# One-core transformer kernel: index heads and top-key search moved up among the mixer's projections

## Chip, cores and metric

The program runs on one core of a Trainium2 chip (trn2). The metric is device time in microseconds (us) for one launch: the median of the runs of a kernel. Lower is better.

## What is computed

The reference is two stacks of two layers on 256 latent tokens of width 1024. The first stack (differential attention, then neighbourhood attention, each with an MLP) is untouched. In each layer of the second stack a gated FFN is followed by a "hybrid mixer", a cross attention and a second FFN. The change is inside the mixer, which runs twice (layers 0 and 1):

```python
def hybrid_mixer(h, positions, w_in, ...):
    proj = h @ w_in          # fox q,k,v | forget | dsa q,k,v | idx_q | idx_k | idx_w | sb q,k,v | gates
    o_fox = fox_attention(fq, fk, fv, log_f)                   # 6 heads, cumulative forget gates
    dq, dk, q_idx, k_idx = [apply_rope(t, positions) ...]       # rotations
    w_idx = idx_w * 8 ** -0.5 * 64 ** -0.5
    o_dsa = dsa_sparse_attention(dq, dk, dv, q_idx, k_idx, w_idx, topk=64)   # 5 heads
    o_sb = stick_breaking_attention(sq, sk, sv)                # 5 heads
    merged = g0 * (o_fox @ w_fox) + g1 * (o_dsa @ w_dsa) + g2 * (o_sb @ w_sb)
    return merged @ w_out

# inside dsa_sparse_attention, for each block of 128 queries
head_scores = relu(einsum('bqhd,bkd->bqhk', qib, k_idx))        # 8 index heads
score = einsum('bqhk,bqh->bqk', head_scores, wb)                # weighted sum over the heads
_, idx = top_k(where(causal, score, -inf), topk)                # the 64 best keys of each query
```

## The kernel before

The program is written by hand for each engine, with semaphores between them. TensorE's (PE's) order in the mixer is a fixed sequence of **blocks**: a block is the work that one slot of weights feeds. Each weight matrix is multiplied in three passes of reduced-precision halves (`passes`: low times high, high times low, high times high), so a block of 256 columns is 48 matmuls in two output groups.

The weights' way: SP's DMA queue fills `ring` (RING = 3 slots) in the order of `second_weights`; ScalarE's `prepare` (L1487) copies a slot rounded into `Wh`, in two halves; VectorE's `prepare` (L1993) subtracts it from the slot into `Wl`; PE waits for both halves (`split_slot`). `Wh` and `Wl` have SPLIT = 2 slots, so ScalarE can prepare block p only once PE has finished block p - 2, and SP loads block p once block p - 3 has been split. Every engine runs its own list strictly in order.

PSUM is taken from two pools of four banks each, in rotation: pool A (tiles `pa`) holds projections, index heads, gates and transposed probabilities and is emptied by ScalarE; pool V (`pv`) holds rotations, scores and attention outputs and is emptied by VectorE. A group takes the next bank and first waits until that bank's last content has been read (`pool.taken`), whoever is to read it.

An **index head** is one small matmul of `index` on PE into a bank of pool A (128x128 for the first 128 queries, t = 0; 128x256 for the rest, t = 1), a Relu of ScalarE into `TMP` (L1785), and one multiply-add into `score` on VectorE (L2458, L2460). There are 16 of them, in groups: four, four (t = 0), four, two, two (t = 1). A **rotation** is one matmul on PE (`rotate`) and three VectorE operations. The **search** (`search`) does 8 rounds of MAX8 and MATCH_REPLACE8 over the scores of each t, then two closing operations; a round is L2401 and L2402.

Before the change the order of blocks is: fox q, k (3 blocks), fox v (2), sparse q, k (3), sparse v (2), index q (2), index k (1), stick q, k (3), stick v (2), then gates. Rotations follow from the index k block on. The first index group stands behind the last stick q, k block, two more behind stick v, the last two in the first two steps of the attention loop. That loop (`attention`) has per step a score matmul, a gate tile (24 matmuls; two make a block), transposes T and an output; VectorE masks the scores, and once ScalarE has taken the exponential it scales the probabilities, for which PE's T waits. The search for both t is spread over steps 0 to 11 of this loop, on VectorE (`beside`).

Of the kernel before, what the change touches and what calls it, by code (L numbers as in the profile page):

```python
# [25 lines left out]
ALU = mybir.AluOpType  # L26
# [3 lines left out]
P = 128  # L30
D = 1024
KT = D // P
S = 256
# [223 lines left out]
TURNS = ((0, 3), (3, 6), (6, 9), (9, 11))  # L257
# [11 lines left out]


def search_part(i):


    if i < 4:
        return 0, i, 4
    return (1, i - 4, 8) if i < STICK_FROM else None
# [29 lines left out]
def program(nc, I, out):  # L306
    ctx = ExitStack()
    with ctx:
# [106 lines left out]
        FK, cum = G[:, GATE_TILES - N_FOX:, :], RQ[:, 0, 0:S]  # L415
# [201 lines left out]
        def second_weights(l):  # L617
            ffn_weights(I["ffn1_w_gu_2"][l], I["ffn1_w_down_2"][l])
            w = I["w_in_2"][l]
            by_columns(w, O_FOX, 2 * FOX_W)  # L620
            halves_of_rows(w, 2 * FOX_W, FOX_W + N_FOX)
            for o in (O_DSA, O_SB):
                columns(w, o, 256)
                if o == O_DSA:
                    dsa = w[:, o:o + 3 * DSA_W].rearrange("(t p) n -> p t n", p=P)
                    iw = w[:, O_IW:O_IW + N_IDX].rearrange("(t p) n -> p t n", p=P)
                    block_of(KT, P + LAST_Q, (0, KT, 0, HEAD, WHOLE, dsa[:, :, 256:256 + HEAD]),
                             (0, KT, HEAD, N_IDX, WHOLE, iw),
                             (0, KT, LAST_Q, P, WHOLE, dsa[:, :, 256 + HEAD:256 + HEAD + P]))
                else:  # L630
                    columns(w, o + 256, 192)
                columns(w, o + 448, 256)
                halves_of_rows(w, o + 2 * DSA_W, DSA_W)
                if o == O_DSA:
                    by_columns(w, O_IQ, O_IK)
                    ik = w[:, O_IK:O_IK + HEAD].rearrange("(t p) n -> p t n", p=P)
                    block_of(KT, P, *[(0, KT, c, HEAD, WHOLE, ik) for c in (0, HEAD)])
# [119 lines left out]
        def _(pe):  # L757
# [492 lines left out]
            def section_pairs(tag):  # L1250

                for j, (offsets, wide) in enumerate((((0, P), (P, P)), ((0, LAST_Q), (LAST_Q, P)), ((0, P), (P, P)))):
                    linear(A, (tag, "qk"), 2 * j, offsets, hx, S, wide=wide)

# [8 lines left out]
            def mixer(l):  # L1263
                pe.wait_ge(const_late, 16)
                norm(("mix", l), LAT)
                for n in range(3):
                    linear(A, ("fqk", l), 2 * n, (0, P), hx, S, n == 0)
                section_values(("fv", l), FOX_W + N_FOX)
                tag = ("dsa", l)
                section_pairs(tag)  # L1270
                section_values(("dv", l), DSA_W)
# [5 lines left out]
                pe.wait_ge(a_free, A.nth(((("dsa", l), "qk"), 2)))  # L1277
                if V.taken():
                    pe.wait_ge(v_free, V.taken())
                b = V.take(("iw", l))  # L1280
                for t in range(2):
                    m = nc.tensor.transpose(b[:, t * N_IDX:(t + 1) * N_IDX], DQ[HEAD:LAST_Q, 2, t * P:(t + 1) * P],
                                            C("ident")[HEAD:LAST_Q, HEAD:LAST_Q])
                m.then_inc(v_full, 1)

                turns = rotations(l)

                def index(n):
                    for t, h in index_steps(n):
                        nk = P * (t + 1)  # L1290
                        group(A, ("ix", l, t, h), lambda b: b[:, 0:nk],
                              [(IQ[sub(h), h // 2, t * P:(t + 1) * P], IK[sub(h), 0, 0:nk], None)])

                for key, n, x in turns[slice(*TURNS[0])]:
                    rotate(key, n, x)
                for j, offsets in enumerate(((0, P), (0, HEAD), (0, P))):
# [9 lines left out]
                    for key, n, x in turns[slice(*TURNS[j + 1])]:  # L1306
                        rotate(key, n, x)
                pe.wait_ge(q_ready, seen.more(q_ready, 5))
                index(0)
                section_values(("sv", l), SB_W)  # L1310
                for n in range(2):
                    index(1 + n)
# [72 lines left out]
                def behind(i):  # L1385
                    if i < 2:
                        index(3 + i)
                    if gate_tile(i) is not None:
                        gate(gate_tile(i))
# [69 lines left out]
        def _(act):  # L1459
# [316 lines left out]
            def index(l, n):  # L1776

                for t, h in index_steps(n):
# [44 lines left out]
            def mixer(l):  # L1823
                norm(("mix", l), LAT, RS, split=True, rest=True)
                for j in range(N_FOX):
# [6 lines left out]
                    if j % 2:  # L1832
                        prepare()
                section_values(("fv", l), FV)
                dsa_section(("dsa", l))
# [4 lines left out]
                section_values(("dv", l), DV)  # L1840
                pairs_of((("iq", l), "qk"), [IQ[:, j, :] for j in range(4)])
                copy((("ik", l), 0), IK[:, 0, :], lambda b: b[:, 0:S])
                prepare()
                section(("sb", l), SQb, SK)
                index(l, 0)
                section_values(("sv", l), SV)
                for n in range(2):
                    index(l, 1 + n)
# [14 lines left out]
                def gate_of(i):  # L1863


                    if 1 <= i < 3:
                        index(l, 2 + i)
# [89 lines left out]
        def _(dve):  # L1957
# [469 lines left out]
            def mixer(l):  # L2427
                norm(("mix", l), "mix", l * KT)
                prepare((1,))
                for _ in range(3):  # L2430
                    prepare()
                prepare()
                for t in range(2):
                    dve.wait_ge(a_free, A.nth((("fv", l), t)))
                    ins = v.tensor_tensor(fga[:, t, :], fga[:, t, :], bfg[:, l, :], ALU.add)
                ins.then_inc(fb_ready, 1)
                dve.wait_ge(fb_ready, seen.more(fb_ready))
                for _ in range(1 + 5 + 2):
                    prepare()
                dve.wait_ge(fe_ready, seen.more(fe_ready))  # L2440
                for c in (0, HEAD):
                    ins = v.scalar_tensor_tensor(fgw[:, :, c:c + N_FOX], fga[:, :, :], 0.0, fg[:, :, :], ALU.min, ALU.subtract)
                ins.then_inc(f_ready, 1)
                dve.wait_ge(v_full, V.nth(("iw", l)))
                b = V.bank(("iw", l))
                v.tensor_scalar(wix[:, :, :].rearrange("p t h -> p (t h)"), b[:, 0:2 * N_IDX], float(np.float32(N_IDX ** -0.5)),
                                float(np.float32(HEAD ** -0.5)), ALU.mult, ALU.mult).then_inc(v_free, 1)
                dve.wait_ge(v_free, V.nth(("iw", l)))
                prepare()

                def index(n):
                    for t, h in index_steps(n):
                        i = h + t * N_IDX
                        dve.wait_ge(a_free, A.nth(("ix", l, t, h)))
                        x = TMP[:, i % 2, 0:P * (t + 1)]
# [8 lines left out]
                if l == 0:  # L2464
                    dve.wait_ge(rope_ok, seen.more(rope_ok, 2))
                turns = rotations(l)

                def turned(first, end):
                    for key, n, x in turns[first:end]:
                        dve.wait_ge(a_free, A.nth((key, n)))  # L2470
                        rotated(x, x.shape[0], (key, n, "r"), C("cos"), C("sin"), wide_queries(key, n))

                turned(*TURNS[0])
                for j in range(3):
                    prepare()
                    if j == 0:
                        copy_in(("cum", l), cum, lambda b: b[:, 0:S])
                        dve.wait_ge(v_free, V.nth(("cum", l)))
                    turned(*TURNS[j + 1])
                    if j == 0:  # L2480
                        for h in range(N_FOX):
                            r, c = other_rows(h), h if h % 2 else HEAD + h
                            ins = v.tensor_scalar(FK[r, h, :], cum[r, :], C("ident")[r, c:c + 1], None, ALU.mult)
                        ins.then_inc(ch_ready, 1)
                        dve.wait_ge(ch_ready, seen.more(ch_ready))
                index(0)
                for n in range(2):
                    prepare()
                for n in range(2):
                    index(1 + n)  # L2490
# [23 lines left out]
                def beside(i):  # L2514
                    if 1 <= i < 3:
# [247 lines left out]
```

## Time and profile before

| | |
|---|---|
| median of 3 runs | 2697.66 us (2694.38 to 2697.72) |
| profiled execution, own time | 2695.38 us |
| its span in the trace | 2693.6 us |
| PE busy | 2560.0 us, 95% of the span |
| VectorE (DVE) busy | 1693.3 us, 63% |
| ScalarE (ACT) busy | 1241.4 us, 46% |
| mean granted PE clock | 0.976 of full speed |
| mixer of layer 0, from its norm to the end of its attention loop | 1394 to 1611 us of the span |
| mixer of layer 1, the same | 2133 to 2351 us |

Busy time of PE is modelled to the end of pipelined matmuls and so overstates; what a stretch costs is read from the starts of its instructions. The two mixers are the same program and show the same pattern.

### The profile page before, as it was taken

To read this page: it belongs to the slowest core of one execution; us is meant where nothing else is said; L and a number is where in the kernel's file an instruction comes from. 1 tells how busy PE (TensorE), PEld (TensorE's weight loads), DVE (VectorE), ACT (ScalarE), POOL (GpSimd) and SP (SyncE) were. 2 spreads that over 40 slices of the span, in tenths; PEclk is the share of its full clock that TensorE was granted. 3 is DMA by queue.
4 is the path that set the end of the run, shared out by engine and by line. 5 is a ranking of instruction groups with operands and counts; after the bars stand their busy time and mean duration, and the time that the engine had idled before them with its cause. 6 is when DMAs were issued, how large, how long until landed. Compare 5 with 4: busy or idle time off the path is not lost.

```text
span 2693.6 us, 43193 instructions
## 1 busy us (share of the span) xinstructions
PE 2560.0 (95%) x17661; PEld 2284.5 (85%) x17661; DVE 1693.3 (63%) x3137; ACT 1241.4 (46%) x2260; POOL 168.3 (6%) x219
## 2 busy tenths in 40 slices
PE   6999889999989999999999999999999999999998
PEld 3666568888867689999999879899999998798998
DVE  4664835454475566677655877676666558777764
ACT  3444733323255554454444455554544444555543
POOL 1000100000034210000000010000000000100001
PEclk8999999999989999999999999999999999999999
DMA  7655622223326335456555324466765553254654
GB/s 253 204 178 191 217 78 94 94 94 96 107 76 121 86 97 169 160 169 176 165 169 170 123 74 164 126 178 168 201 177 168 166 165 125 73 163 126 188 160 122
DMA packets 503524, 392.78 MB, mean 146 GB/s; under 512 B 26024, under 2 KB 472752, under 8 KB 503328
## 3 DMA queue, kind: packets, MB, share of 16 engines
q1 hardware_dynamic: 500528, 383.87, 47.0%
q0 software_dynamic: 2080, 3.53, 1.1%
q8 instruction: 140, 2.29, 0.4%
q10 hardware_dynamic: 720, 2.62, 0.3%
q14 instruction: 56, 0.46, 0.1%
HBM read 388.94 MB, written 1.05 MB: 145 GB/s over the span
## 4 chain that ended last, share of the span: by engine, by line
PE 82%; DVE 11%; ACT 3%; DMA 2%; issue 2%; POOL 1%; SPq 0%; DVEq 0%; ACTq 0%
PE pv L797 43%; PE pa L797 29%; PE pv L762 4%; DVE Wl L1993 3%; PE pa L762 3%; ACT Wh L1487 2%; PE pa L767 1%; PE pa L949 1%; DMA ring<-in_w_mod_dram 1%; DVE HTl L2000 0%; DVE TMP L2078 0%; POOL BIG L2697 0%; DVE T L2066 0%; DVE HTl L2085 0%; DVE TMP L2100 0%
## 5 line engine op out<-in xcount | busy, mean ns | idle before, releaser
L1993 DVE TENSOR_TENSOR Wl<-ring,Wh 128x1024 fp32r<-128x1024 f32 (+5 forms) x688 | 753.4, 1136 | 307.9 <-ACT Wh L1487 304.9
L1487 ACT ACTIVATE Wh<-ring 128x1024 fp32r<-128x1024 f32 (+5 forms) x688 | 641.1, 980 | 496.2 <-PE pv L797 466.1
L797 PE MATMUL pa<-HTl,Wh 128*128 128x256 f32 (+2 forms) x1648 | 538.4, 327 | 39.6 <-DVE HTl L2085 23.9
L797 PE MATMUL pv<-HTl,Wh 128*128 128x256 f32 (+1 forms) x1872 | 546.9, 292 | 16.4 <-DVE Wl L1993 6.9
L797 PE MATMUL pv<-HTh,Wl 128*128 128x256 f32 (+1 forms) x1872 | 538.9, 288 | 0.0
L797 PE MATMUL pv<-HTh,Wh 128*128 128x256 f32 (+1 forms) x1872 | 538.4, 288 | 0.0
L797 PE MATMUL pa<-HTh,Wl 128*128 128x256 f32 (+2 forms) x1648 | 523.0, 317 | 0.0
L797 PE MATMUL pa<-HTh,Wh 128*128 128x256 f32 (+2 forms) x1648 | 522.2, 317 | 0.0
L797 PEld LDWEIGHTS pv<-HTl,Wh 128*128 128x128 f32 x1872 | 360.2, 192 | 31.0 <-DVE Wl L1993 8.9
L797 PEld LDWEIGHTS pa<-HTl,Wh 128*128 128x128 f32 (+1 forms) x1648 | 321.7, 195 | 76.4 <-issue 45.3
L797 PEld LDWEIGHTS pv<-HTh,Wh 128*128 128x128 f32 x1872 | 360.6, 193 | 3.0
L797 PEld LDWEIGHTS pv<-HTh,Wl 128*128 128x128 f32 x1872 | 360.4, 193 | 2.8
L797 PEld LDWEIGHTS pa<-HTh,Wl 128*128 128x128 f32 (+1 forms) x1648 | 322.1, 195 | 19.9 <-issue 1.4
L797 PEld LDWEIGHTS pa<-HTh,Wh 128*128 128x128 f32 (+1 forms) x1648 | 321.5, 195 | 18.4
L797 PE MATMUL pv<-HID2l,Wh 128*128 128x256 f32 x704 | 199.2, 283 | 0.0
L797 PE MATMUL pv<-HID2h,Wl 128*128 128x256 f32 x704 | 199.2, 283 | 0.0
L797 PE MATMUL pv<-HID2h,Wh 128*128 128x256 f32 x704 | 199.2, 283 | 0.0
L797 PE MATMUL pv<-HID1l,Wh 128*128 128x512 f32 (+1 forms) x512 | 172.0, 336 | 0.0
L797 PE MATMUL pv<-HID1h,Wl 128*128 128x512 f32 (+1 forms) x512 | 172.0, 336 | 0.0
L797 PE MATMUL pv<-HID1h,Wh 128*128 128x512 f32 (+1 forms) x512 | 172.0, 336 | 0.0
L2115 DVE SCALAR_TENSOR_TENSOR XT<-pv,MOD,XT 128x256 f32<-128x256 f32 x216 | 95.7, 480 | 112.7 <-PE pv L797 111.9
L797 PEld LDWEIGHTS pv<-HID2l,Wh 128*128 128x128 f32 x704 | 135.2, 192 | 0.0
(260 smaller groups left out, 3485.8 us busy)
## 6 DMA issues: line engine op xcount, KB each, us to landing
ring<-in_ffn_w_gu_dram SPq DMA_DIRECT2D x176, 512.0 KB, 5.1
ring<-in_w_mlp_dram SPq DMA_DIRECT2D x64, 1024.0 KB, 5.2
ring<-in_w_mod_dram SPq DMA_DIRECT2D x48, 1024.0 KB, 5.6
ring<-in_ffn_w_down_dram SPq DMA_DIRECT2D x64, 704.0 KB, 4.6
ring<-in_w_in_dram SPq DMA_DIRECT2D x42, 1024.0 KB, 5.1
ring<-in_a_w_qkv_dram SPq DMA_DIRECT2D x12, 1024.0 KB, 5.2
ring<-in_b_w_qkv_dram SPq DMA_DIRECT2D x12, 1024.0 KB, 5.1
ring<-in_w_out_dram SPq DMA_DIRECT2D x8, 1024.0 KB, 5.0
```

The lines of the kernel that those rows point to most:

```text
L762: m = nc.tensor.matmul(o, lhsT=lhsT, rhs=rhs, start=start, stop=stop)
L767: m = nc.tensor.transpose(o, x, C("ident"))
L797: m = nc.tensor.matmul(o, lhsT=x, rhs=y, start=first and j == 0, stop=last and j == 2)
L949: m = nc.tensor.matmul(mod_sum[32 * j:32 * j + 32, 0:256], lhsT=cT[:, k, 30 - 2 * at:62 - 2 * at], rhs=w[:, k, :], start=at == 0 and k < 4 ...
L1487: ins = nc.scalar.activation(Wh[rows, p % SPLIT, a:b], ring[rows, i % RING, a:b], ACT.Copy)
L1993: ins = v.tensor_tensor(Wl[rows, p % SPLIT, a:b], ring[rows, i % RING, a:b], Wh[rows, p % SPLIT, a:b].bitcast(F32), ALU.subtract)
L2115: m = v.scalar_tensor_tensor(XT[:, k, half], b[:, at:at + S], MOD[:, i, gate * KT + k, w:w + 1], XT[:, k, half], ALU.mult, ALU.add)
```

## The change

The weights of the index heads are loaded, and their blocks multiplied, first. The new order of blocks is, numbered from 0: index q (0, 1), index k (2), sparse q, k (3 to 5), fox q, k (6 to 8), fox v (9, 10), sparse v (11, 12), stick q, k (13 to 15), stick v (16, 17), gates (18 on). `TURNS`, `INDEXED` and `SEARCHED` say behind which block rotations, index groups and search rounds stand. The index groups (four, four, four, two, two heads) stand behind blocks 6, 7, 8, 10 and 12. The search rounds stand on VectorE behind the preparation of blocks 11 to 13 (t = 0) and 16 to 19 (t = 1), all ahead of the attention loop. `TMP` is cut into four quarters for the Relus, where it had two halves, and the copy of the cumulative forget gates moves to another half of `RQ`. The arithmetic and the number of instructions of each kind stay.

```diff
-TURNS = ((0, 3), (3, 6), (6, 9), (9, 11))
+TURNS = {1: (0, 2), 2: (2, 4), 3: (4, 6), 4: (6, 7), 5: (7, 9), 6: (9, 11)}
+INDEXED = {6: 0, 7: 1, 8: 2, 10: 3, 12: 4}
+SEARCHED = {11: ((0, 0), (0, 1)), 12: ((0, 2),), 13: ((0, 3),), 16: ((1, 0), (1, 1)), 17: ((1, 2), (1, 3)),
+            18: ((1, 4), (1, 5)), 19: ((1, 6), (1, 7))}
...
 @@ tensor: mixer
                 for n in range(2):
-                    linear(A, (("iq", l), "qk"), 2 * n, (0, P), hx, S)
+                    linear(A, (("iq", l), "qk"), 2 * n, (0, P), hx, S, n == 0)
+                turned(1)
...
+                section_pairs(("dsa", l), after_pair)
+                for n in range(3):
+                    linear(A, ("fqk", l), 2 * n, (0, P), hx, S)
+                    if n == 0:
+                        turned(6)
+                        pe.wait_ge(q_ready, seen.more(q_ready, 5))
+                    index(6 + n)
+                section_values(("fv", l), FOX_W + N_FOX)
+                index(10)
+                section_values(("dv", l), DSA_W)
+                index(12)
...
 @@ scalar: index, mixer
-                    if i >= 2:
-                        act.wait_ge(ix_used, l * 2 * N_IDX + i - 1)
-                    nc.scalar.activation(TMP[:, i % 2, 0:nk], b[:, 0:nk], ACT.Relu).then_inc(a_free, 1)
+                    if i >= 4:
+                        act.wait_ge(ix_used, l * 2 * N_IDX + i - 3)
+                    nc.scalar.activation(quarter(TMP, i % 4)[:, 0:nk], b[:, 0:nk], ACT.Relu).then_inc(a_free, 1)
...
                     ins.then_inc(a_free, 1)
                     if j % 2:
                         prepare()
+                        index(l, 6 + j // 2)
...
 @@ vector: mixer
+                for b_ in range(2, 20):
                     prepare()
+                    done_ = b_ - 2
+                    if done_ == 5:
+                        index_weights()
+                    if done_ in TURNS:
+                        for key, n, x in turns[slice(*TURNS[done_])]:
...
+                    if done_ in INDEXED:
+                        index(INDEXED[done_])
...
+                    for t, part in SEARCHED.get(b_, ()):
+                        search(t, part, SEARCH_PARTS[t])
...
                 def beside(i):
-                    if 1 <= i < 3:
-                        index(2 + i)
-                    if search_part(i) is not None:
-                        search(*search_part(i))
```

ScalarE's list around the first index group, before. `BIG<-pa 128x256` are the copies of a projection block's two outputs, `Wh<-ring` is the preparation of a later block, `TMP<-pa` are the Relus; here behind the last stick q, k block and around stick v:

```order
L1556 ACTIVATE BIG<-pa 128x256 x2
L1487 ACTIVATE Wh<-ring 128x640 x2
L1785 ACTIVATE TMP<-pa 128x128 x4
L1487 ACTIVATE Wh<-ring 128x1024 x2
L1803 ACTIVATE BIG<-pa 128x320 x2
L1487 ACTIVATE Wh<-ring 128x1024 x2
L1785 ACTIVATE TMP<-pa 128x128 x4
L1785 ACTIVATE TMP<-pa 128x256 x4
```

The same engine with the change, behind the three fox q, k blocks (6, 7 and 8), whose two outputs are copied in halves of 64 partitions (`64x256 x4`):

```order
L1839 ACTIVATE BIG<-pa 64x256 x4
L1492 ACTIVATE Wh<-ring 128x1024 x2
L1790 ACTIVATE TMP<-pa 128x128 x4
L1839 ACTIVATE BIG<-pa 64x256 x4
L1492 ACTIVATE Wh<-ring 128x780 x2
L1790 ACTIVATE TMP<-pa 128x128 x4
L1839 ACTIVATE BIG<-pa 64x256 x4
L1492 ACTIVATE Wh<-ring 128x780 x2
L1790 ACTIVATE TMP<-pa 128x256 x4
```

In both lists a group of Relus stands behind a preparation. The groups that stood behind one preparation of 640 columns per half, and behind one of 1024, now stand behind 1024, 780 and 780.

VectorE's list at the entry of the attention loop, before. `Lb,nm<-pv` masks a score, `Pb<-Pb,rr` scales probabilities, `RQ` rows are the search:

```order
L1993 TENSOR_TENSOR Wl<-ring,Wh 128x1024 x4
L2460 SCALAR_TENSOR_TENSOR XQ<-TMP,wix,XQ 128x128 x4
L2458 TENSOR_SCALAR XQ<-TMP,wix 128x256
L2460 SCALAR_TENSOR_TENSOR XQ<-TMP,wix,XQ 128x256 x3
L2191 ISA Lb,nm<-pv,con 128x128
L2191 ISA nm 128x1
L2399 TENSOR_TENSOR RQ<-XQ,con 128x128
L2401 MAX top_88<-RQ 128x8
L2402 MATCH_REPLACE RQ<-top_88,RQ 128x128
```

The same place with the change; the two `Wl` rows prepare blocks 18 and 19:

```order
L1996 TENSOR_TENSOR Wl<-ring,Wh 128x1024 x2
L2404 MAX top_88<-RQ 128x8
L2405 MATCH_REPLACE RQ<-top_88,RQ 128x256
L2404 MAX top_88<-RQ 128x8
L2405 MATCH_REPLACE RQ<-top_88,RQ 128x256
L1996 TENSOR_TENSOR Wl<-ring,Wh 128x1024 x2
L2404 MAX top_88<-RQ 128x8
L2405 MATCH_REPLACE RQ<-top_88,RQ 128x256
L2404 MAX top_88<-RQ 128x8
L2405 MATCH_REPLACE RQ<-top_88,RQ 128x256
L2407 TENSOR_SCALAR RQ<-RQ 128x256
L2408 TENSOR_TENSOR RQ<-RQ,con 128x256
```

Index sums stood ahead of the first masked score; now four rounds of the search for t = 1 and its two closing operations stand there, around the two preparations.

## Rows read from the trace of the kernel before

**Rows 1.** The page: the chain that ended last, by engine.

```profile
PE 82%; DVE 11%; ACT 3%; DMA 2%; issue 2%; POOL 1%; SPq 0%; DVEq 0%; ACTq 0%
```

**Rows 2.** Three stretches of mixer 0: length, busy us by engine, granted clock, DMA.

```profile
1394.00:1464.00 70.00, 65.78 (x502) 65.33 (x501) 31.96 (x45) 36.43 (x68) 0.00 (x0) 0.98 0.52 152
1464.00:1509.00 45.00, 41.91 (x284) 37.32 (x283) 39.51 (x89) 18.15 (x40) 0.00 (x0) 0.92 0.47 147
1509.00:1560.00 51.00, 50.10 (x389) 46.79 (x388) 42.21 (x130) 26.31 (x66) 0.00 (x0) 1.00 0.34 104
```

**Rows 3.** PE in order of time, first index group: start, us, [idle before].

```profile
1487.12 1.02 PE L762 MATMUL pv<-BIG,con 128*128 128x256 f32 x4
1488.08 0.72 PE L762 MATMUL pa<-BIG 64*128 64x128 f32 x8
1489.26 0.38 PE L797 MATMUL pa<-Wl,HTh 128*128 128x320 f32 x1 [0.47 <-ACT TMP L1785]
```

**Rows 4.** PE in order of time, from stick v's end to attention step 2.

```profile
1496.47 1.08 PE L762 MATMUL pa<-BIG 64*128 64x128 f32 x8
1499.13 0.86 PE L762 MATMUL pa<-BIG 64*128 64x256 f32 x4 [1.57 <-ACT TMP L1785]
1501.04 1.60 PE L762 MATMUL pa<-BIG 64*128 64x256 f32 x4 [1.05 <-ACT TMP L1785]
...
1509.15 0.39 PE L762 MATMUL pv<-BIG 128*128 128x128 f32 x2
1509.46 0.70 PE L762 MATMUL pa<-BIG 64*128 64x256 f32 x4
1510.09 0.39 PE L797 MATMUL pa<-HTl,Wh 128*128 128x256 f32 x1
```

**Rows 5.** ScalarE in order of time: copies of projections, preparations, Relus.

```profile
1417.29 0.77 ACT L1830 ACTIVATE BIG<-pa 64x256 f32<-64x256 f32 x2 [2.11 <-PE pa L797]
1418.08 1.60 ACT L1487 ACTIVATE Wh<-ring 128x780 fp32r<-128x780 f32 x2
...
1487.32 0.38 ACT L1556 ACTIVATE BIG<-pa 128x256 f32<-128x256 f32 x1 [2.49 <-PE pa L797]
1487.60 1.35 ACT L1487 ACTIVATE Wh<-ring 128x640 fp32r<-128x640 f32 x2
1488.85 0.43 ACT L1785 ACTIVATE TMP<-pa 128x128 f32<-128x128 f32 x2
...
1496.91 1.99 ACT L1487 ACTIVATE Wh<-ring 128x1024 fp32r<-128x1024 f32 x2
```

**Rows 6.** VectorE in order of time: a preparation, a masked score, a search round.

```profile
1497.99 2.36 DVE L1993 TENSOR_TENSOR Wl<-ring,Wh 128x1024 fp32r<-128x1024 f32 x2 [0.15 <-ACT Wh L1487]
...
1504.00 0.29 DVE L2191 CUSTOM_DVE_ANT_0 Lb<-pv,con 128x128 f32<-128x128 f32 x1
...
1549.04 0.41 DVE L2401 MAX8 top<-RQ 128x8 f32<-128x256 f32 x1
...
1550.01 0.29 DVE L2404 TENSOR_SCALAR RQ<-RQ 128x256 f32<-128x256 f32 x1
1550.33 0.43 DVE L2405 TENSOR_TENSOR RQ<-RQ,con 128x256 f32<-128x256 f32 x1
```

**Rows 7.** PE's waits, 2226 to 2263 us: total, times, longest.

```profile
PE pa L797 <- DVE Wl L1993: 0.9, 1, 0.9
```

**Rows 8.** The chain: 96 matmuls of 256 columns, twice: start, us.

```profile
1039.81 11.53 PE pv L797 x96
...
1056.70 13.00 PE pa L797 x96
```

**Rows 9.** Three stretches that begin with an idle PE: columns as in Rows 2.

```profile
74.20:80.50 6.30, 4.30 (x23) 2.47 (x24) 6.13 (x8) 1.90 (x4) 0.00 (x0) 0.73 0.18 50
1592.50:1598.50 6.00, 4.22 (x30) 4.07 (x31) 3.21 (x8) 1.81 (x4) 2.34 (x2) 1.00 0.29 112
2331.00:2336.70 5.70, 3.91 (x15) 3.39 (x15) 3.28 (x8) 1.88 (x4) 2.34 (x2) 0.70 0.30 115
```

More of the change, by code:

```diff
@@ L1276, in mixer, with after_pair @@
                 used(A, (("ik", l), 0))
[L1277 to L1295, printed above, removed]
+                turned(2)
+                def after_pair(j):
+                    if j == 2:
+                        index_weights()
+                    turned(3 + j)
+                section_pairs(("dsa", l), after_pair)
[9 more added lines that the diff above has]
+                index(12)
                 for j, offsets in enumerate(((0, P), (0, HEAD), (0, P))):
@@ L1385, in behind @@
                 def behind(i):
-                    if i < 2:
-                        index(3 + i)
                     if gate_tile(i) is not None:
@@ L1774, in ffn, with index @@
                 square(KT - 1, LAT, ((tag, "dn"), KT - 1))
-            def index(l, n):
-                for t, h in index_steps(n):
+            def index(l, block_):
+                for t, h in index_steps(INDEXED[block_]):
                     nk = P * (t + 1)
@@ L1824, in mixer @@
                 norm(("mix", l), LAT, RS, split=True, rest=True)
+                pairs_of((("iq", l), "qk"), [IQ[:, j, :] for j in range(4)])
+                copy((("ik", l), 0), IK[:, 0, :], lambda b: b[:, 0:S])
+                prepare()
+                dsa_section(("dsa", l))
                 for j in range(N_FOX):
@@ L1839, in mixer @@
                 nc.scalar.activation(fg[:, :, :], fg[:, :, :], ACT.Ln, bias=C("ones")[:, 0:1]).then_inc(fe_ready, 1)
[L1840 to L1843, printed above, removed]
+                index(l, 12)
                 section(("sb", l), SQb, SK)
-                index(l, 0)
                 section_values(("sv", l), SV)
-                for n in range(2):
-                    index(l, 1 + n)
                 def stick(step_):
@@ L2427, in mixer @@
             def mixer(l):
[L2428 to L2449, printed above, removed]
+                if l == 0:
+                    dve.wait_ge(rope_ok, seen.more(rope_ok, 2))
+                turns = rotations(l)
                 def index(n):
@@ L2462, in index @@
                         dve.wait_ge(ix_used, seen.more(ix_used))
[L2464 to L2474, printed above, removed]
-                    prepare()
[L2476 to L2490, printed above, removed]
+                def index_weights():
+                    dve.wait_ge(v_full, V.nth(("iw", l)))
+                    b = V.bank(("iw", l))
+                    v.tensor_scalar(wix[:, :, :].rearrange("p t h -> p (t h)"), b[:, 0:2 * N_IDX], float(np.float32(N_IDX ** -0.5)),
+                                    float(np.float32(HEAD ** -0.5)), ALU.mult, ALU.mult).then_inc(v_free, 1)
+                    dve.wait_ge(v_free, V.nth(("iw", l)))
@@ new lines, in forget_sums @@
+                def forget_sums():
+                    copy_in(("cum", l), cum, lambda b: b[:, 0:S])
+                    dve.wait_ge(v_free, V.nth(("cum", l)))
+                    for h in range(N_FOX):
+                        r, c = other_rows(h), h if h % 2 else HEAD + h
+                        ins = v.tensor_scalar(FK[r, h, :], cum[r, :], C("ident")[r, c:c + 1], None, ALU.mult)
+                    ins.then_inc(ch_ready, 1)
+                    dve.wait_ge(ch_ready, seen.more(ch_ready))
```

82 lines of the change are left out of this document (54 added, 28 removed).

## The prediction

> **What bounds the kernel now.** I read the chain that ended last first: PE carries 82% of it [rows 1], so a change to ScalarE and VectorE work is worth only what it takes from or adds to PE's waiting. I then cut mixer 0 by stage [rows 2]. In the early projections (1394 to 1464) VectorE is busy 31.96 of 70 us and ScalarE 36.43: there is room, in total, for what moves there. In 1464 to 1509, where rotations and index heads stand now, VectorE is busy 39.51 of 45 us and the granted clock averages 0.92. In the attention loop's first part VectorE is busy 42.21 of 51 us, but PE 50.10, at clock 1.00: the search there is already hidden. So the change can win in the second stretch and hardly in the third.
>
> What the index heads cost PE now: the first group is followed by 0.47 us of idle before the next block may start [rows 3]. The others stand between 1496.47 and 1509.15, 12.68 us [rows 4]. The work in that stretch: four heads of t = 0 in about 0.6 us (1488.08 to 1489.26 less the idle 0.47, less the pipeline's end), six of t = 1 in 1.9 (two take 1509.46 to 1510.09, 0.63 us), two scores in 0.7 (one takes 1509.15 to 1509.46), and a gate of 24 matmuls in 2.9 (96 take 11.53 [rows 8]). That is 6.1 us, so 6.6 are lost, part as idle (1.57 and 1.05), part because the clock fell to its lower level. Add 0.47, and 0.9 that PE waits once for a split block in the loop, behind search rounds [rows 7]. **Loss now: 8.0 us a mixer**, all of which could go.
>
> **The change, part by part.** The matmuls, Relus, sums, search rounds and loads keep their number and size; only places change.
>
> *The new index groups behind blocks 6, 7, 8.* Pool A has four banks. Behind fox q, k (two banks) a group of four heads takes the other two and those two again, so the next block's first output needs the bank of the group's first head, which is free only after that head's Relu. ScalarE's list puts a preparation between the copies and the Relu. The row of before shows the same construction once: the block ends (next start) at 1487.12, copy at 1487.32, preparation (2 x 640) at 1487.60, Relu at 1488.85, PE goes on at 1489.26 [rows 3, 5]: 0.41 us behind the Relu's start. With the change the copies are the split ones, 0.79 us from start to start of the preparation (1417.29 to 1418.08), and the preparations longer: 1.99 us for 2 x 1024, 1.60 for 2 x 780, each some 0.1 less until the next start, as 1.35 is against 1.25 (1487.60 to 1488.85) [rows 5]. From the end of the block, T:
> - behind block 6: 0.2 + 0.79 + 1.9 + 0.41 = T + 3.3. PE has two rotations (0.9, from 1487.12 to 1488.08 [rows 3]) and four heads (0.6): idle 1.8.
> - behind block 7: 0.2 + 0.79 + 1.5 + 0.41 = T + 2.9, work 0.6: idle 2.3, the first 0.6 of it inside the group, whose fourth head needs the bank of the output copied last.
> - behind block 8: T + 3.0 (the Relu is wider), work 1.3: idle 1.7.
>
> Sum 5.8 us a mixer. The two groups of two heads behind blocks 10 and 12 take banks that have long been emptied, and the next block takes the banks of v's outputs: 0. The four quarters of `TMP` keep the first four Relus from waiting for VectorE.
>
> *Rotations, sums and search behind the projections, on VectorE.* A block of 48 matmuls lasts 5.8 us, its preparation takes 2.36 [rows 6], two rotations some 2.8, so 5.2: it fits, with about 1.8 us of lateness allowed because a preparation can end that much before its block starts. A search round of 256 columns is 0.97 (1549.04 to 1550.01), of 128 some 0.7. Behind block 11's preparation four rounds and one addition are 3.1 us next to 1.56 of preparation, in a v half of 4.3; the v halves are the tight places, and adding the times through blocks 9 to 15 I find each block split 0.3 us or more before PE asks. Cost 0, bound 1.5 a mixer if one of them is late.
>
> *The entry of the attention loop.* Let T17 be the end of stick v (1496.47 before). A stick v half lasts 3.6 us. Block 18: ScalarE starts 0.2 after the first half's end, VectorE 1.08 later (1496.91 to 1497.99 [rows 5, 6]) and is done at T17; two rounds, T17 + 1.9. Block 19: ScalarE at T17 + 0.44, VectorE could start at T17 + 1.5, starts at 1.9, ends 4.2. Two rounds and the two closing operations, 0.78: T17 + 6.9. Only then is the first score masked; mask 0.3, exponential, reciprocal and scaling together about 1.5: T17 + 8.4. PE has three scores (1.0) and two gates (5.8) to do until its first transpose asks for that: T17 + 6.7. **A new wait of 1.7 us**, where now there is none (the first score is masked at 1504.00, and the first transpose is not kept waiting). Queued behind it on PE is the rest of the loop. Bounds 0 and 3.
>
> *In the loop.* The search goes, so the wait of 0.9 [rows 7] goes; counted above. Behind step 12 nothing changes.
>
> *Loads.* SP issues them in the new order, behind the same ring. Block p's load starts when block p - 3 is split and is wanted when p - 2 is done; PE waits for no load in the mixer now, and I find no place where the short blocks take the slack away. Cost 0.
>
> *The clock.* 96 matmuls of 256 columns take 11.53 us at full clock and 13.00 when the granted clock falls at their start: 1.5 us a fall [rows 8]. What brings a fall: an idle of 2.0 us (6.30 less 4.30) is followed by one, an idle of 1.8 us is not in mixer 0 (6.00 less 4.22, clock 1.00) and is in mixer 1 (5.70 less 3.91, clock 0.70) [rows 9]. The new idles are 1.8, 2.3, 1.7, 1.7: I take one fall as sure and the other three as even chances, 2.5 falls, 3.75 us a mixer. Bounds none and four (0 to 6).
>
> The Trainium skill ("TensorE: Matmul & The Clock Gate", "Why this matters for your kernels") lets the clock fall only after an idle gap longer than any of these. By it no new idle here would cost clock time and the sum would end near no change; the fall behind 2.0 us [rows 9] disagrees with it, so I give it to a rival and not to the forecast.
>
> **Sum.** After: 5.8 + 1.7 + 3.75 = 11.25 us a mixer. Before: 8.0. Difference +3.25, twice +6.5 us. Against the profiled execution (2695.4) 2701.9; that execution lies 2.3 under the median of 2697.7, so **2704 us** for the median.
>
> **Rivals.**
> - *The clock stays up.* The same idles, no falls or one: 7.5 to 9 against 8.0, so 2696.7 to 2699.7. For it: mixer 0's idle of 1.8 us at clock 1.00. Against: the idle of 2.0, and that two idles of 1.57 and 1.05 close together brought one here. This is where the skill's rule would put it.
> - *Faster: PE hardly waits behind the fox blocks.* If the first Relu came as soon as it did at the one place shown, each group would cost 0.47 us and bring no fall: 1.4 + 1.7 = 3.1 against 8.0, twice -4.9, 2687.9; without the wait at the transpose too, 2684.5. It decides from the Relu's start: under T + 2.1 behind each fox block, three new idles are under 0.9. For it: the stretch the heads leave is the only one with low clock. Against: the order of ScalarE's list and the length of its preparations.
> - *VectorE falls behind in the projections.* Rotations, sums and rounds make two v blocks late by 1.5 us each, with a fall behind each: +6 a mixer on the forecast at worst, +4 likely, 2712.
> - *The change does nothing to the waits*, because the heads wait as much as before: that is the first rival's time.
>
> **How the numbers follow.** Forecast as worked out (2701 to 2708): 0.42. Clock stays up: 0.26. Faster: 0.22. VectorE behind: 0.10. A difference of 0.2% (5.4 us) is about what a measurement of this kernel can tell from no change, so slower begins at 2703.1 and faster at 2692.3. Of the forecast's case 0.32 lies above 2703.1 and 0.10 under; with VectorE's case, slower 0.42. Same: 0.26 and 0.10, 0.36. Faster 0.22. The range leaves out 0.1 at each end: 2688 to 2712.
>
> **What would show it.** Right: in each mixer three idles of PE, of 1.7 to 2.3 us, that end with a Relu into `TMP`, behind the three fox q, k blocks; one idle of 1 to 3 us at the first transpose of probabilities, ended by the scaled `Pb`; and no idle at the later index groups. Low clock in two to four places of the mixer in place of one in the second stretch. The loop's wait for a split block gone. Wrong: the Relus start within 2 us of the blocks' ends; or the clock stays at 1.00 through them; or the first transpose does not wait; or PE waits for `Wl` among blocks 9 to 17.

## The result, and the profile after

The changed kernel takes 2701.65 us in the median of 21 runs (2695.23 to 2704.7), the kernel before 2696.88 us (21 runs, 2694.38 to 2700.48): ratio 1.0018, 95% interval 1.0012 to 1.0023, or 4.8 us slower. The forecast was 2704 (+6.5). The 4.8 us are clear of zero, but less than the 5.4 us that the prediction took as the least that can be told from no change; by its own line the result falls under "same" (0.36) and not under "slower" (0.42). Busy times of all engines are within 2.4 us of those before; the profiled execution's span is 2698.9 us for 2693.6.

First PE around the first of the moved index groups in mixer 0 of the changed kernel, in order of time: start, duration in us, and in brackets the idle before. It answers to [rows 3].

```profile
1443.19 1.02 PE L758 MATMUL pv<-BIG,con 128*128 128x256 f32 x4
1444.15 0.72 PE L758 MATMUL pa<-BIG 64*128 64x128 f32 x8
1446.63 0.36 PE L793 MATMUL pa<-HTl,Wh 128*128 128x256 f32 x1 [1.77 <-DVE Wl L1996]
```

The first row is two rotations, the second the four heads, the third the next block, 1.77 us late. The two other groups of four heads, behind blocks 7 and 8:

```profile
1454.03 0.71 PE L758 MATMUL pa<-BIG 64*128 64x128 f32 x6
1454.96 0.49 PE L758 MATMUL pa<-BIG 64*128 64x128 f32 x2 [0.22 <-ACT BIG L1839]
1456.97 0.36 PE L793 MATMUL pa<-HTl,Wh 128*128 128x256 f32 x1 [1.53 <-DVE Wl L1996]
...
1464.37 1.62 PE L758 MATMUL pa<-BIG 64*128 64x256 f32 x8
1467.42 0.42 PE L793 MATMUL pa<-Wl,HTh 128*128 128x390 f32 x1 [1.43 <-ACT TMP L1790]
```

ScalarE in the same three places, copies of the block's last output, preparation, Relus, against [rows 5]:

```profile
1443.39 0.77 ACT L1839 ACTIVATE BIG<-pa 64x256 f32<-64x256 f32 x2 [2.11 <-PE pa L793]
1444.18 2.00 ACT L1492 ACTIVATE Wh<-ring 128x1024 fp32r<-128x1024 f32 x2
1446.21 0.79 ACT L1790 ACTIVATE TMP<-pa 128x128 f32<-128x128 f32 x4
...
1454.93 1.60 ACT L1492 ACTIVATE Wh<-ring 128x780 fp32r<-128x780 f32 x2
1456.55 0.28 ACT L1790 ACTIVATE TMP<-pa 128x128 f32<-128x128 f32 x1
...
1465.27 1.60 ACT L1492 ACTIVATE Wh<-ring 128x780 fp32r<-128x780 f32 x2
1466.89 0.39 ACT L1790 ACTIVATE TMP<-pa 128x256 f32<-128x256 f32 x1
```

The Relus start at 1446.21, 1456.55 and 1466.89, and PE goes on 0.42, 0.42 and 0.53 us later, each time. The profile names the subtraction into `Wl` as what ended the first two idles. That subtraction prepares block 8 and block 9, while PE goes on with 7 and 8; experiments 1 and 9 below settle that it is the Relu.

VectorE at the entry of the attention loop, against [rows 6]: preparation, last rounds of the search, then the first masked score (L2194); and PE's first transpose behind it.

```profile
1513.39 2.36 DVE L1996 TENSOR_TENSOR Wl<-ring,Wh 128x1024 fp32r<-128x1024 f32 x2
...
1517.96 0.43 DVE L2408 TENSOR_TENSOR RQ<-RQ,con 128x256 f32<-128x256 f32 x1
1518.42 0.29 DVE L2194 CUSTOM_DVE_ANT_0 Lb<-pv,con 128x128 f32<-128x128 f32 x1
...
1519.48 0.29 DVE L2202 TENSOR_SCALAR Pb<-Pb,rr 128x128 f32<-128x128 f32 x1
```

```profile
1519.83 0.33 PE L763 MATMUL pa<-con,Pb 128*128 128x128 f32 x1 [1.80 <-DVE Pb L2202]
```

Last the same mixer by stage, columns as in [rows 2]: projections up to block 6, the three groups of four heads with the blocks behind them up to fox v's end, the rest of the projections, the entry of the loop.

```profile
1399.90:1443.10 43.20, 43.10 (x332) 42.13 (x333) 31.20 (x56) 17.97 (x32) 0.00 (x0) 0.96 0.51 148
1443.10:1478.00 34.90, 29.96 (x177) 27.90 (x177) 16.28 (x35) 13.90 (x34) 0.00 (x0) 0.85 0.26 79
1478.00:1511.00 33.00, 33.00 (x253) 32.16 (x250) 25.68 (x61) 16.59 (x31) 0.00 (x0) 1.00 0.59 182
1511.00:1530.00 19.00, 17.20 (x140) 16.85 (x140) 14.34 (x45) 10.51 (x25) 0.00 (x0) 1.00 0.50 151
```

But for the 1.8 us at the transpose, all that is lost lies in the second row: 4.9 us of idle in 34.9 and a granted clock of 0.85, from three falls to the lower level, one behind each idle. In the first and third rows PE is busy throughout, and in the fourth but for the 1.8 us, which no fall followed. The 0.96 of the first row is a fall behind the norm, where PE idles 4.2 us; the kernel before has it too. From the mixer's first projection matmul to the last of the loop's waits for GpSimd, mixer 0 takes 207.5 us for 204.1, mixer 1 207.5 for 205.6: 5.2 us together, of the 5.3 between the two profiled executions.

### The profile page after: what moved, and what is told of

The parts are those of the page before. It is cut to its first block, busy times and chain, and to the rows that moved or that the text cites. A ratio compares the mean times of both kernels' runs of the same rounds, so it can differ in the third digit from the quotient of the medians.

```text
span 2698.9 us, 43181 instructions
## 1 busy us (share of the span) xinstructions
PE 2557.6 (95%) x17661; PEld 2287.4 (85%) x17661; DVE 1691.7 (63%) x3137; ACT 1241.2 (46%) x2260; POOL 169.0 (6%) x219
## 3 DMA queue, kind: packets, MB, share of 16 engines
HBM read 388.94 MB, written 1.05 MB: 144 GB/s over the span
## 4 chain that ended last, share of the span: by engine, by line
PE 83%; DVE 10%; ACT 3%; DMA 2%; issue 1%; POOL 1%; SPq 0%; DVEq 0%; ACTq 0%
PE pv L793 43%; PE pa L793 30%; PE pv L758 4%; DVE Wl L1996 3%; PE pa L758 3%; ACT Wh L1492 2%; PE pa L763 1%; PE pa L945 1%; DMA ring<-in_w_mod_dram 1%; DVE HTl L2003 0%; DVE TMP L2081 0%; POOL BIG L2701 0%; DVE T L2069 0%; DVE HTl L1981 0%; DVE HTl L2088 0%
## 5 line engine op out<-in xcount | busy, mean ns | idle before, releaser
L1996 DVE TENSOR_TENSOR Wl<-ring,Wh 128x1024 fp32r<-128x1024 f32 (+4 forms) x688 | 753.1, 1136 | 302.6 <-ACT Wh L1492 299.6
L1492 ACT ACTIVATE Wh<-ring 128x1024 fp32r<-128x1024 f32 (+4 forms) x688 | 641.1, 980 | 510.8 <-PE pv L793 466.7
L793 PE MATMUL pa<-HTl,Wh 128*128 128x256 f32 (+1 forms) x1648 | 541.3, 328 | 44.3 <-DVE HTl L2088 23.9
L793 PE MATMUL pa<-HTh,Wl 128*128 128x256 f32 (+1 forms) x1648 | 524.5, 318 | 0.0
L793 PE MATMUL pa<-HTh,Wh 128*128 128x256 f32 (+1 forms) x1648 | 523.8, 318 | 0.0
L793 PEld LDWEIGHTS pa<-HTl,Wh 128*128 128x128 f32 x1648 | 323.2, 196 | 77.4 <-issue 44.8
L793 PEld LDWEIGHTS pa<-HTh,Wl 128*128 128x128 f32 x1648 | 323.5, 196 | 20.4 <-issue 1.4
L793 PEld LDWEIGHTS pa<-HTh,Wh 128*128 128x128 f32 x1648 | 322.8, 196 | 18.4
```

What stands on the lines that cost most here:

```text
L793: m = nc.tensor.matmul(o, lhsT=x, rhs=y, start=first and j == 0, stop=last and j == 2)
L1492: ins = nc.scalar.activation(Wh[rows, p % SPLIT, a:b], ring[rows, i % RING, a:b], ACT.Copy)
L1996: ins = v.tensor_tensor(Wl[rows, p % SPLIT, a:b], ring[rows, i % RING, a:b], Wh[rows, p % SPLIT, a:b].bitcast(F32), ALU.subtract)
```

## The experiments

Each is a version of the changed kernel (of the kernel before where it says so), timed in five rounds beside the kernel before. Times are medians. In the first group of four the kernel before took 2695.57, in the second 2695.69, in the last two 2696.47; beside the changed kernel it took 2696.88. So a difference between versions of two groups can carry 1.3 us that is not theirs, and where it matters the difference is given a second time "group by group": each version less the kernel before of its own group, and one result less the other.

**1. Relus ahead of the preparation.**

```diff
                     if j % 2:
-                        prepare()
                         index(l, 6 + j // 2)
+                        prepare()
```

> The changed kernel, but on ScalarE the Relus of the three index groups behind the fox q, k blocks stand ahead of the preparation instead of behind it; nothing else moves. Theory (PE waits for the bank of the group's first head, and that for its Relu, which stands behind 1.6 to 2.0 us of preparation): the Relu starts about 1.0 us behind the block's end, PE may go on at about 1.4. Idle behind block 6 from 1.77 to 0, behind block 7 from 1.75 (0.22 and 1.53) to about 0.8, behind block 8 from 1.42 to about 0.3, and none of the three clock falls (1.5 each). Together about 8.4 a mixer, 17 us: 2685 against 2701.7 for the changed kernel, 12 below the kernel before. Rival (the profile names the subtraction into Wl as what ended the first two idles, so PE waits for a split block): ScalarE's preparation now ends 0.8 to 1.2 us later, the idles stay or grow, 2700 to 2706. Rival (idle costs its own length only, the clock falls for other reasons): 3.9 a mixer, 2694.

2682.67 us, ratio to before 0.9945 (0.9932 to 0.9959). 19 us less than with the change (17.7 group by group), by the order of two lines. PE's waits in mixer 0 of this version, 1440 to 1560 us (waited for: total, times, longest):

```profile
PE pa L763 <- DVE Pb L2202: 1.8, 1, 1.8
PE pa L793 <- ACT TMP L1790: 0.2, 1, 0.2
PE pa L758 <- ACT BIG L1839: 0.2, 1, 0.2
```

Of the three idles 0.2, 0.2 and nothing are left, no fall is left between norm and loop in either mixer, and block 7 takes 5.9 us where it took 7.4. The rival of the split block falls: the preparation ends later here (behind block 6 VectorE's part starts 3.3 us after the block's end, with the change 2.2), and PE does not wait for it.

**2. Only the middle group's Relus ahead.**

```diff
+                    if j == 3:
+                        index(l, 6 + j // 2)
                     if j % 2:
                         prepare()
+                    if j in (1, 5):
                         index(l, 6 + j // 2)
```

> The changed kernel, but only the Relus behind block 7 stand ahead of the preparation. This takes away one idle and one clock fall of the three. Theory: idle there from 1.75 to about 0.8 and no fall behind it, 0.95 + 1.5 = 2.4 a mixer, 4.9 us, 2697, level with the kernel before; the idles behind blocks 6 and 8 as they were. Rival (idle costs only its length): 1.9 us, 2700. Rival (the clock falls anyway, a little later, since two of the idles stay): also 2700, with three falls still in the records.

2692.24 us, ratio 0.9989 (0.9981 to 0.9998): 9.4 us less than with the change (8.1 group by group), nearly twice the 4.9 expected. The two windows over blocks 7 to 9 of mixers 0 and 1 tell why:

```profile
1442.00:1478.50 36.50, 33.09 (x209) 30.76 (x208) 20.46 (x47) 15.97 (x38) 0.00 (x0) 0.91 0.33 102
2184.00:2215.00 31.00, 27.59 (x190) 25.75 (x189) 19.95 (x45) 14.62 (x36) 0.00 (x0) 1.00 0.34 103
```

Both hold the same two idles, 1.77 and 1.42 us. In mixer 0 a fall followed each (clock 0.91), in mixer 1 none (1.00). So the length of the idle does not decide by itself: the same place with the same idle has a fall in one mixer and none in the other. With this edit two of four such idles have one. With all three idles in place it is six of six in the profiled execution of the changed kernel, five of six in experiment 3 and four of six in experiment 6. That fewer idles close together make each fall rarer fits these counts, but is not shown by them.

**3. Four search rounds into the loop's first steps.**

```diff
-            18: ((1, 4), (1, 5)), 19: ((1, 6), (1, 7))}
+            }
 ...
                 def beside(i):
+                    if i < 4:
+                        search(1, 4 + i, SEARCH_PARTS[1])
```

> The changed kernel, but the last four rounds of the search for t = 1 stand in steps 0 to 3 of the attention loop on VectorE instead of ahead of the first masked score. Theory (the 1.80 us idle at the first transpose is VectorE being late with the first score): that idle goes, the three at the index groups stay at 1.77, 1.53 and 1.42, 3.6 us less in all, about 2698, that is +1 on the kernel before. Rival (the first transpose waits for something else, as ScalarE's exponential behind its preparation): idle and time as with the change, 2701.7. Rival (the rounds delay the preparation in the loop): the wait for a split block of 0.9 us returns and half of the gain is lost, 2700.

2701.44 us, ratio 1.0022 (1.0013 to 1.003): no gain in the median. PE's waits, 1500 to 1560 us:

```profile
PE pa L793 <- DVE Wl L1996: 0.6, 1, 0.6
```

The 1.8 at the transpose is gone and 0.6 for a split block has come back, as the second rival had it: in step 3 the last round and the closing operations stand right ahead of the preparation. The net can be read from a stretch that holds the same instructions in both kernels: from the fourth head behind block 7 (with the change at 1454.96) to the loop's first wait for the transposed probabilities `PT` (1569.03). It has the same two clock falls in both and lasts 112.95 us here for 114.07, in mixer 0 and in mixer 1 alike. So 1.1 us a mixer are won. The median does not show them; in the profiled execution mixer 0 has one more clock fall in its stick steps and mixer 1 one fewer behind its index groups. The medians of 11 and 21 runs do not settle 2 us of 2700.

**4. Both edits.**

> Both edits: the Relus ahead of the preparation behind the fox blocks, and four rounds of the search in the attention loop. Theory: the gains add, 17 and 3.6 us, 2681, 0.6% under the kernel before; no idle over 1 us between the mixer's norm and the stick steps of the attention loop. Rival (with the idles gone, VectorE is the next bound: rotations, sums and rounds in front of the v blocks): PE waits for Wl among blocks 9 to 17, 2686 or more.

2683.88 us, ratio 0.9954 (0.9941 to 0.9966), where 2681 was expected: with the Relus first, too, rounds in steps 0 to 3 bring nothing that the median shows. The stretch of experiment 3, here without a clock fall, lasts 106.9 us in both mixers for 108.0 in experiment 1: 1.1 us a mixer again. PE waited for no split block among blocks 9 to 17.

**5. The last rounds where no preparation stands.** Experiment 1, with the four rounds behind blocks 18 and 19 taken out of `SEARCHED` as in experiment 3, and:

```diff
                 def beside(i):
+                    if i in (4, 6, 8, 10):
+                        search(1, 2 + i // 2, SEARCH_PARTS[1])
```

> The changed kernel with the Relus ahead of the preparation behind the fox blocks, and the last four search rounds for t = 1 in steps 4, 6, 8 and 10 of the attention loop, where no preparation stands. Against the version that had them in steps 0 to 3, the 0.64 us wait for a split block should not come back: the wait of 1.8 us at the first transpose goes and nothing takes its place. Theory: 3.6 us under the version with the Relus alone, 2679. Rival (what is won at the entry is lost in the loop again): 2682 to 2684, as the two versions before.

2679.13 us, ratio 0.9931 (0.9918 to 0.9943), 3.5 us under experiment 1. With five runs of each that difference is uncertain by about as much (the means differ by 3.5 with a standard error of 1.8), so the trace has to tell. PE's waits in mixer 0, 1410 to 1550 us, are now all these:

```profile
PE pa L793 <- ACT TMP L1790: 0.2, 1, 0.2
PE pa L758 <- ACT BIG L1839: 0.2, 1, 0.2
```

The ends of the stretch, in mixer 0 of experiment 1 and then of this version:

```profile
1454.81 0.48 PE L758 MATMUL pa<-BIG 64*128 64x128 f32 x2 [0.22 <-ACT BIG L1839]
1562.80 0.38 PE L758 MATMUL pv<-PT,BIG 128*128 128x128 f32 x1 [0.45 <-ACT PT L1561]
...
1452.18 0.48 PE L758 MATMUL pa<-BIG 64*128 64x128 f32 x2 [0.22 <-ACT BIG L1839]
1558.15 0.38 PE L758 MATMUL pv<-PT,BIG 128*128 128x128 f32 x1 [0.45 <-ACT PT L1561]
```

108.0 us against 106.0, with the granted clock at 1.00 in both, and mixer 1 gives the same: 2.0 us a mixer. So the wait at the transpose does cost its 1.8 us, and the rounds are free once they stand in a step without a preparation. This beats both kernels.

**6. The search wholly in the loop, heads at the new places.**

```diff
-SEARCHED = {11: ((0, 0), (0, 1)), ...}
+SEARCHED = {}
 ...
+                    if i < 4:
+                        search(0, i, SEARCH_PARTS[0])
+                    elif i < STICK_FROM:
+                        search(1, i - 4, SEARCH_PARTS[1])
```

> The changed kernel with the whole search put back into steps 0 to 11 of the attention loop, as before the change; index heads and rotations stay at their new places. It tells what moving the search is worth by itself. Theory: the wait at the first transpose goes (1.8 a mixer), a wait of 0.6 to 0.9 for a split block in the loop comes back, so 1 us a mixer less than with the change, 2699.5: moving the search costs more than it brings. The three idles at the index groups and their falls are as with the change. Rival (the search weighs on the loop): the loop gets longer than the 1.8 us won, 2702 or more.

2700.04 us, ratio 1.0013 (1.0004 to 1.0022). PE waits 0.9 us for a split block in the loop and not at the transpose. That is 1.6 us less than with the change, but 0.4 group by group, which is no difference. The trace is plainer: with the same two clock falls the stretch of experiment 3 lasts 114.12 us in mixer 0, for 114.07 with the change. The 1 us a mixer that was expected is not there: the 1.8 is gone, 0.9 is back as a wait, and the loop is longer by the rest. Moving the search by itself neither brought nor cost anything.

**7. The kernel before, with `TMP` in quarters.**

```diff
-                    if i >= 2:
-                        act.wait_ge(ix_used, l * 2 * N_IDX + i - 1)
-                    nc.scalar.activation(TMP[:, i % 2, 0:nk], ...
+                    if i >= 4:
+                        act.wait_ge(ix_used, l * 2 * N_IDX + i - 3)
+                    nc.scalar.activation(quarter(TMP, i % 4)[:, 0:nk], ...
```

> The kernel before, with one part of the change alone: TMP in four quarters, so a Relu waits for the index sum four heads back and not two. Order of all engines as before. Theory: of the two idles in the second stretch the 1.57 stays (the Relu behind the preparation, as at the new places) and the 1.05 goes (that Relu waited for an index sum behind VectorE's preparation); with less idle close together the clock fall of 6.8 us there shortens or goes. 1 to 3.5 us a mixer, 2689 to 2694 against 2695.6. Rival (the sums are late anyway and PE waits as long in another place of the stretch): no change, 2695.6.

2690.1 us, ratio 0.9978 (0.9968 to 0.9988). Of the two idles in [rows 4] the 1.57 stays and the 1.05 is gone, in both mixers. This part of the change is a gain of 5.6 us by itself, which the change as a whole more than gave back. The idle that went is 2.1 us of it; in the profiled execution the low clock beside the index groups is also shorter in mixer 0, with a granted clock of 0.87 from 1496 to 1509 for 0.74, and no shorter in mixer 1.

**8. The old order of blocks, quarters, and Relus ahead of the preparation.** From the kernel before: `index(l, 0)` ahead of the last preparation of stick q, k, `index(l, 1)` between stick v's copies and its last preparation, VectorE's list to match.

```diff
-                section_values(("sv", l), SV)
-                for n in range(2):
-                    index(l, 1 + n)
+                section_values(("sv", l), SV, lambda: index(l, 1))
+                index(l, 2)
 ...
                 for n in range(2):
                     prepare()
-                for n in range(2):
                     index(1 + n)
```

> The kernel before in its old order of blocks, with TMP in quarters and with the first three index groups' Relus ahead of the preparation on ScalarE (VectorE's third group stands ahead of, not behind, block 19's preparation's followers, to match). Theory: what costs time is a Relu behind a preparation, wherever the heads stand; the idles 0.47 and 1.57 fall to under 0.5 together, 1.05 goes, the clock stays up: 5 us a mixer less, 2685 to 2687, near the 2683 of the new order with the same edit. Rival (the heads' place is what matters): 2692 or more, and the new order is needed for the gain.

2695.36 us, ratio 0.9996 (0.9987 to 1.0005): the rival's number, and worse than quarters alone. (The profiled execution, at 2691.06, was the fastest of the eleven.) PE's waits, 1490 to 1515 us, and ScalarE at the longest:

```profile
PE pa L762 <- ACT TMP L1785: 3.1, 2, 2.5
```

```profile
1503.16 0.51 ACT L1618 ACTIVATE Pb<-Lb,nm 128x256 f32<-128x256 f32 x1 [1.61 <-DVE nm L2193]
...
1503.66 0.64 ACT L1785 ACTIVATE TMP<-pa 128x256 f32<-128x256 f32 x2
```

The wait moved, and the clock is at its lower level behind it (granted 0.51 from 1504.1 to 1511.0). PE comes to the loop earlier, and its last index group needs banks that the Relus behind two exponentials empty; those wait for VectorE, which is still at index sums and the search. In the old order the last heads stand inside the loop, tied to its latency. The new places have blocks behind them and nothing else for ScalarE to wait for, which fits the 12.7 us between this version and experiment 1. How much of it is the heads' place is open, for the search differs too: its first rounds stand here between the two masked scores that the exponentials wait for (1501.26 to 1502.69), and no run has the old places without them.

**9. The heads in pairs, Relus left behind the preparation.** The groups of two stand behind eight blocks; the search for t = 0 moves behind blocks 13, 14, 16 and 17, that for t = 1 into steps 4 to 11 of the loop.

```diff
-INDEXED = {6: 0, 7: 1, 8: 2, 10: 3, 12: 4}
+INDEXED = {6: 0, 7: 1, 8: 2, 10: 3, 12: 4, 13: 5, 14: 6, 15: 7}
+SEARCHED = {13: ((0, 0),), 14: ((0, 1),), 16: ((0, 2),), 17: ((0, 3),)}
 ...
-            if n < 2:
-                return [(0, 4 * n + h) for h in range(4)]
-            return [(1, h) for h in ((0, 1, 2, 3), (4, 5), (6, 7))[n - 2]]
+            return [(n // 4, 2 * (n % 4) + h) for h in range(2)]
```

> The changed kernel with its Relus left behind the preparation, but the 16 index heads in eight groups of two, behind blocks 6, 7, 8, 10, 12, 13, 14 and 15; the search for t = 0 follows behind the preparation of blocks 13, 14, 16 and 17, that for t = 1 is in steps 4 to 11 of the attention loop. It tests the bank of pool A from the other side: two heads and two outputs are four banks, so the next block takes a bank whose content was copied ahead of the preparation. Theory: no idle over 0.5 us behind any group though the Relus are as late as before, no fall there, no wait at the first transpose, one wait for a split block of 0.9 us in the loop: 2681 to 2684. Rival (what counts is that the Relu is late, since VectorE and PE follow it in other ways): idles of 1.4 us and more stay, 2690 or more.

2679.03 us, ratio 0.9937 (0.9925 to 0.995). ScalarE behind block 6, first the copies, then preparation and the two Relus:

```profile
1441.55 0.77 ACT L1838 ACTIVATE BIG<-pa 64x256 f32<-64x256 f32 x2 [2.10 <-PE pa L790]
1442.34 2.01 ACT L1490 ACTIVATE Wh<-ring 128x1024 fp32r<-128x1024 f32 x2
1444.37 0.45 ACT L1788 ACTIVATE TMP<-pa 128x128 f32<-128x128 f32 x2
```

The Relu starts at 1444.37, as late behind the copies as with the change, but PE began block 7 at 1442.72, 1.65 us ahead of it. Two outputs and two heads fill the four banks once; the next block's first output takes the bank of the last block's first. No wait of PE is left in 1410 to 1550 us. The wait of 0.9 for a split block, which was expected, did not come. Where the total is under experiment 1's, that is not the banks' doing alone: the search no longer delays the first transpose either.

**10. In pairs, and the Relus ahead.** Both lists of experiment 9 with `index` ahead of `prepare`.

> The kernel with the heads in pairs, and with the Relus ahead of the preparation as well. Theory: with no bank to wait for, the Relu's place is worth nothing any more: the time of the version in pairs, within 2 us. Rival (the place of the Relu has a worth of its own, or costs something by delaying the preparation): a difference of 3 us or more either way.

2680.82 us, ratio 0.9945 (0.9931 to 0.9959): within 2 us of experiment 9, as expected. A wait of 0.48 us for a split block, that of the first gate, has come in each mixer. With no bank to wait for, the place of the Relu is worth nothing, so the bank was the whole of the wait.

## Why the prediction was right

*The bank wait behind blocks 6, 7 and 8.* Worked out: PE goes on at T + 3.3, 2.9 and 3.0 with idles of 1.8, 2.3 and 1.7. Measured: 3.44 (1443.19 to 1446.63), 2.94 and 3.05, idles 1.77, 1.75 in two pieces, 1.43. The rotations and heads take 1.7, 1.2 and 1.6 us of PE with the pipeline's ends, more than the 1.5, 0.6 and 1.3 assumed; the sum of the idles is 4.9 for 5.8, and two of the three are under the 1.7 to 2.3 us that the prediction named as its sign. Experiments 1 and 9 take the wait away from either side, the late Relu and the fourth bank, and both times it goes whole. Shown.

*The wait at the loop's entry.* 1.80 for 1.7, and the first score is masked 7.2 us behind stick v's end (1511.25 to 1518.42) for 6.9. Experiment 5 took this wait away and its stretch is 2.0 us a mixer shorter at full clock. Shown.

*No cost from rotations, sums and search in the projections, none from loads.* PE waited for no split block among blocks 9 to 17 and for no load. Right.

*The loop.* The wait of 0.9 for a split block went, as said. But from the first transpose to the first wait for `PT` mixer 0 takes 49.2 us (1519.83 to 1569.03) for 51.0 before (1513.07 to 1564.05): 1.8 are won where the prediction counted 0.9. Since mixer 0 as a whole went up by what the sum had, another term is off by as much the other way; which one, no run shows.

*The clock.* 2.5 falls a mixer were expected: one sure, three at even chances. There were three, behind the three groups, and none behind the 1.8 at the transpose. The price was right: block 7 takes 7.40 us for 5.91 in experiment 1, 1.5 a fall. Experiment 1's 17.7 to 19 us are 2 x (4.9 - 0.4) of idle and six falls of 1.5, 18.

*Luck in the sum.* The idles were put 0.85 us too high, the wait at the entry 0.1 and the falls 0.75 us (half a fall) too low, and they cancel: 4.95 + 1.80 + 3 x 1.5 = 11.25 us a mixer, the prediction's own number. The mechanisms were right; that their sum came out so closely is luck, and the number of falls is that of one execution.

*The loss before.* This is the term that was mis-sized. I took 8.0 us for both mixers from mixer 0. In mixer 1 the stretch of [rows 4] lasts 13.3 us for 12.7, and behind its norm the first projections run at the lower clock for 5.1 us where mixer 0 has 3.2. Mixer 0 went up by 3.3, as the sum had it, mixer 1 by 1.9: 5.2 us between the profiled executions in place of 6.5. Both extra losses lie in where the clock fell in that one execution, so the medians' 4.8 can only be said to agree. Of the 2.35 us between 2704 and 2701.65, 0.8 are the kernel before, whose median over 21 runs is 2696.88 and not 2697.7.

*The rivals.* That the clock stays up after idles under 2 us did not happen behind the index groups of the changed kernel and did in one mixer of experiment 2. The rule of the Trainium skill ("TensorE: Matmul & The Clock Gate", "Why this matters for your kernels"), by which none of these idles should bring a fall, is contradicted by the six that were followed by one. The faster rival asked that the Relu start within 2.1 us of the block's end; it started at 3.0 behind block 6 and at 2.5 behind 7 and 8. Experiment 1 makes its condition true (1446.07 to 1447.55 behind block 6) and is at 2682.7, for the 2687.9 that it priced: 0.2 us of idle was left behind two blocks and none behind the third, where it counted 0.47 each.

## What to carry to other kernels

Where outputs take PSUM banks in rotation, count what stands between one block and the next: a group that goes once round the pool ties the next block to the first item's reader, and everything ahead of that reader in its engine's list becomes PE's wait. Either keep the group no larger than the banks that are left, or put the readers ahead of the long work. Moving work off a stage where it is already hidden brings nothing here (experiment 6), but its new place can be in front of something that PE waits for; put such pieces in steps that have no preparation.

## What the runs showed of the hardware

An idle of 1.4 to 1.8 us of PE was followed by a fall of the granted clock to its lower level, 1.2 of 2.4 GHz, in some places and not in others of the same length. Behind the index groups that still waited it was six of six in the changed kernel, two of four in experiment 2, five of six in experiment 3 and four of six in experiment 6: 17 of 22. At the loop's entry it was none of six (the changed kernel and experiments 1 and 2). In the first place PE comes from the small matmuls of the heads, in the second from a gate's full-size ones; whether that makes the difference no run tests. The same heads with at most 0.2 us of idle behind them (experiments 1 and 9) had no fall. Each fall cost 1.5 us (block 7: 7.40 us for 5.91), so a stretch with such idles costs up to twice what its waits show.

The instruction that the profile names as what ended a wait can be one that merely ended in the same tenth of a microsecond: here it was VectorE's subtraction in two of three, and the Relu ended the wait.
